# Routing chain, latents' weights, row fills and identity products of a decoder step on one core

## The chip, the core and the metric

The program runs on one core of a Trainium2 chip. The metric is the device time of one execution in microseconds (us), lower is better. A core has a matrix engine (TensorE, PE in the rows; PEld is its weight loading), a vector engine (VectorE, DVE), a scalar engine (ScalarE, ACT), a general one (GpSimd, POOL) and one that mainly issues DMAs (SyncE, SP). The engines run their own instruction lists and meet at semaphores. `DVEq`, `ACTq`, `SPq` and `POOLq` in a row mean that engine's own sequencer.

## The reference, cut to what matters

One inference step for 1024 prompt tokens and 64 sample tokens (8 batches of 8 steps) of width 1024, in float32, two layers. Layer 0 mixes by an mLSTM with matrix state, layer 1 by latent attention over a paged cache. Each is followed by a layer norm with a residual, and by a mixture of experts:

```
x = layer_norm(ALPHA * x + gate1 * mixer(x * (1 + scale1) + shift1))
h = x * (1 + scale2) + shift2
scores = sigmoid(h @ router_w); sel = scores + router_b    # 16 experts, 4 groups of 4
grp    = argmax over groups of the sum of the two largest sel
expert = the two largest of sel in that group; wts = scores there, normalised
order  = argsort(expert of all 2 * 1088 choices)           # blocks of 128 rows per expert, padded
y_block = (silu(xb @ w_gate[e]) * (xb @ w_up[e])) @ w_down[e]
x = layer_norm(ALPHA * x + gate2 * (weighted sum of the two rows of each token))
# after layer 0: kva = x @ w_kv_a -> the latents that layer 1 attends to; cq = h @ w_dq
```

## The kernel before, in words

The tokens are nine tiles of 128 rows (the last holds the 64 sample tokens). Products that need float32 accuracy are made of halves: an upper half, rounded by ACT, and a lower one, the rest, taken by DVE; three matmuls (upper x upper, upper weight's rest, lower input) go into one sum. An ordinary f32 matmul is used for small products, and transposes ("turns") are products with the identity.

The program is a row of stages, each its own block with a barrier of all engines at its end: `stage_front`, `stage_mlstm`, `stage_out_proj` of layer 0, `stage_experts` of layer 0, `stage_combine_latents` (adds the experts' rows, normalises, and projects to the latents), `stage_attend`, `stage_out_proj` and `stage_experts` of layer 1, `stage_combine`. Order within an engine is the order in which its code is written; nothing else schedules.

`stage_experts` first routes. On DVE, `choose` (L2230 to L2267) finds the group and the two experts of each token as one-hot masks `oh[0]`, `oh[1]` and adds them to `both`. PE then multiplies `both` by a triangle and by ones (L2060, L2061): each token's number among those of its tile, and each tile's totals. `count` on DVE (L2286 to L2339) carries the totals over the nine tiles, turns counts into blocks of 128 (at most 32 slots are used, so `SLOTS` rows of blocks exist), scans their ends in four doubling steps, gives each choice its place, and splits the place into slot and row one-hot masks (`hot_slot`, `hot_row`). PE multiplies them (L2066, 18 products of 32 columns): the sum is the number of the token in each row of each slot. DVE adds an offset (L2371, `tokens`), POOL gathers the first slot's 128 rows (L1973), PE turns them (L1997), ACT and DVE make the halves (L2097, L2188), and `gate(0, 0)` begins (L2005 to L2007). The tables that tell the loops which expert a slot has (L2344 to L2355) are also DVE's. After that, a loop over slots multiplies gate, up and down; SP loads an expert's three 2 MB weight pieces ahead, ACT and DVE split them, ACT stores each slot's 128 rows of results to `yrows` in DRAM.

At the end of layer 0's experts, SP goes through all 32 slots and copies rows of `h2` into each slot of `yrows` that no expert wrote (L1966; here six), since the next stage gathers from `yrows` and a place must hold numbers. `stage_combine_latents` then begins: SP loads four rows of norm and modulation vectors (L2654), a gate row and w_dq (L2657), ACT issues w_kv_a (L2803), POOL gathers the two rows of results for each token of tiles 0 and 1 (L2705). PE turns the vectors (L2719) and multiplies the raw weights by them (L2723, L2724, "bias"), ACT and DVE scale and split the weights (`upper`, `lower`; L2811, L2927), and PE projects tile by tile (L2751).

`stage_out_proj` multiplies the mixed rows by an output matrix, adds the residual, norms, stores `h2` tile by tile from SP (L1603, two buffers) and computes the router's logits.

## Time and profile before

| what | us |
|---|---|
| time, median of three runs | 2512.7 |
| lowest and highest of them | 2511.21, 2516.4 |
| the profiled execution's own time | 2516.43 |
| its span | 2514.5 |
| TensorE busy in the span | 2265.1 (90%) |
| VectorE, ScalarE, GpSimd busy | 1388.6, 1074.4, 344.8 |

Some stages begin at about (us from the span's start): mLSTM 400.1, experts of layer 0 683, latents 1207.6, attention 1353.6, output projection of layer 1 1837.9, experts of layer 1 1970. The rows shown further down come from the trace of the profiled execution. Its times count from the span's start, so they are compared with each other and with the span; the 1.9 us between span and own time lie outside. "Idle before" in brackets is the engine's idle time just before a row, and behind the arrow is what ended it. A matmul's end is modelled: the distance from one start to the next tells more than a row's own length. TensorE's granted clock is given as a share of its full 2.4 GHz, so 0.50 is its lower level, 1.2 GHz.

### The profile page before, as it was taken

The numbers are of one execution on the slowest core, as the hardware profiler recorded it, in microseconds if no ns is written. First come the engines' busy times: TensorE is split into PE (matmuls) and PEld (weight loads), VectorE is DVE, ScalarE is ACT, GpSimd is POOL, SyncE is SP. The second block draws the span as 40 slices with busy tenths as digits, with TensorE's granted clock in tenths as the row PEclk, the third lists the DMA queues.
The fourth block names the chain that finished last, engine by engine and source line by source line (L and its number), as shares of the span: only waits on it lengthen the run. The fifth ranks groups of instructions, "written<-read, shape, count | busy, mean of one in ns | idle before, by whom it ended". The sixth has DMA issues, their size and how long they took to land. (4 is left out here: it accounts for less than half of the span.)

```text
span 2514.5 us, 39240 instructions
## 1 busy us (share of the span) xinstructions
PE 2265.1 (90%) x11454; PEld 1664.5 (66%) x11454; DVE 1388.6 (55%) x2341; ACT 1074.4 (43%) x1830; POOL 344.8 (14%) x396
## 2 busy tenths in 40 slices
PE   7999997889669999999698999999989399999976
PEld 4766665667458888887486655656577287788851
DVE  4223303678766755764583344434369767755657
ACT  3211213641136645654343343544331256654645
POOL 0000002661011101110110433000000011100103
PEclk8999997999779999999899999999989599999985
DMA  7566655734258867784646644333351388866856
GB/s 276 176 215 217 211 198 150 212 132 136 70 179 296 318 220 272 280 288 159 223 154 198 203 142 143 92 96 98 95 210 43 131 282 315 312 241 219 318 201 220
DMA packets 194484, 499.26 MB, mean 199 GB/s; under 512 B 19345, under 2 KB 39282, under 8 KB 187889
## 3 DMA queue, kind: packets, MB, share of 16 engines
q1 hardware_dynamic: 164910, 403.86, 47.3%
q0 software_dynamic: 18416, 64.11, 7.3%
q10 hardware_dynamic: 11058, 30.06, 3.3%
q8 instruction: 52, 0.85, 0.1%
q14 instruction: 48, 0.39, 0.0%
HBM read 432.41 MB, written 68.70 MB: 199 GB/s over the span
## 5 line engine op out<-in xcount | busy, mean ns | idle before, releaser
L2174 DVE TENSOR_TENSOR e_wl<-e_raw,e_wh 128x1024 fp32r<-128x1024 f32 x384 | 452.2, 1221 | 115.9 <-ACT e_wh L2086 114.3
L2086 ACT CAST e_wh<-e_raw 128x1024 fp32r<-128x1024 f32 x384 | 379.2, 1047 | 87.5 <-DMA e_raw<-in_e_up 29.1
L2005 PE MATMUL e_psG<-e_wh,e_xh 128*128 128x512 f32 x784 | 322.7, 412 | 12.9 <-issue 7.7
L2007 PE MATMUL e_psG<-e_wh,e_xl 128*128 128x512 f32 x784 | 312.4, 399 | 0.0
L2006 PE MATMUL e_psG<-e_wl,e_xh 128*128 128x512 f32 x784 | 311.2, 397 | 0.0
L2005 PEld LDWEIGHTS e_psG<-e_wh,e_xh 128*128 128x128 f32 x784 | 149.3, 190 | 47.8 <-issue 13.4
L2007 PEld LDWEIGHTS e_psG<-e_wh,e_xl 128*128 128x128 f32 x784 | 148.7, 190 | 37.1
L2006 PEld LDWEIGHTS e_psG<-e_wl,e_xh 128*128 128x128 f32 x784 | 149.5, 191 | 31.7
L608 PE MATMUL in_ps<-in_w_upper,in_h_upper 128*128 128x512 f32 x384 | 155.3, 404 | 3.3 <-DVE in_h_lower L328 2.9
L2005 PE MATMUL e_psY<-e_wh,e_hh 128*128 128x512 f32 x392 | 155.4, 397 | 2.8 <-DVE e_hl L2197 2.8
L2007 PE MATMUL e_psY<-e_wh,e_hl 128*128 128x512 f32 x392 | 157.0, 401 | 0.0
L2006 PE MATMUL e_psY<-e_wl,e_hh 128*128 128x512 f32 x392 | 155.8, 397 | 0.0
L609 PE MATMUL in_ps<-in_w_lower,in_h_upper 128*128 128x512 f32 x384 | 150.5, 392 | 0.0
L610 PE MATMUL in_ps<-in_w_upper,in_h_lower 128*128 128x512 f32 x384 | 150.4, 392 | 0.0
L2188 DVE TENSOR_TENSOR e_xl<-e_psX,e_xh 128x512 fp32r<-128x512 f32 x98 | 67.2, 688 | 126.0 <-ACT e_xh L2097 126.0
L2097 ACT CAST e_xh<-e_psX 128x512 fp32r<-128x512 f32 x98 | 57.4, 588 | 169.8 <-PE e_psG L2007 130.2
L1973 POOL DMA_INDIRECT e_xg<-h,e_tok x47 | 68.9, 1466 | 398.9 <-PE e_psX L1997 398.9
L293 DVE TENSOR_TENSOR in_w_lower<-in_w_raw,in_w_upper 128x512 fp32r<-128x512 f32 x40 | 27.7, 692 | 173.2 <-ACT in_w_upper L287 172.5
L735 ACT ACTIVATE in_out<-in_ps 128x512 f32<-128x512 f32 (+1 forms) x54 | 32.2, 597 | 206.7 <-PE in_ps L610 202.1
L1624 PE MATMUL o_ps<-o_w_halves,o_mix_halves 128*128 128x512 f32 (+1 forms) x256 | 104.6, 409 | 16.3 <-DVE o_z L1777 7.6
L3564 ACT COPY x<-a_psP 128x512 f32<-128x512 f32 (+3 forms) x112 | 52.3, 497 | 127.7 <-PE a_psP L3411 117.6
L608 PEld LDWEIGHTS in_ps<-in_w_upper,in_h_upper 128*128 128x128 f32 x384 | 72.6, 189 | 48.1 <-ACT in_out L735 23.2
(605 smaller groups left out, 4394.8 us busy)
## 6 DMA issues: line engine op xcount, KB each, us to landing
e_raw<-in_e_gate SPq DMA_DIRECT2D x32, 2048.0 KB, 11.6
e_raw<-in_e_up SPq DMA_DIRECT2D x32, 2048.0 KB, 9.5
e_raw<-in_e_down SPq DMA_DIRECT2D x32, 2048.0 KB, 8.0
x<-in_ada_w SPq DMA_DIRECT2D x40, 1024.0 KB, 5.3
yrows<-e_y ACTq DMA_DIRECT2D x49, 512.0 KB, 6.3
x<-in_cache SPq DMA_DIRECT2D x64, 320.0 KB, 3.4
a_pages<-in_cache SPq DMA_DIRECT2D x64, 320.0 KB, 3.5
qkvo<-in_out SPq DMA_DIRECT2D x48, 256.0 KB
```

The lines of the kernel that those rows point to most:

```text
L608: T.matmul(dst, up, high[:, k, :], start=(k == 0), stop=False)
L609: T.matmul(dst, up, low[:, k, :], start=False, stop=False)
L610: mm = T.matmul(dst, lw, high[:, k, :], start=False, stop=(k == KD - 1))
L1624: T.matmul(dst, up, wh[k][:, cols], start=(k == 0), stop=False)
L1973: nc.gpsimd.indirect_dma_start(xg[:], None, g.h2, bass.IndirectOffsetOnAxis(rows, axis=0)).then_inc(s_x, 16)
L2005: T.matmul(out, upper[:, k, :], wh[:, z, cols], start=k == 0, stop=False)
L2006: T.matmul(out, upper[:, k, :], wl[:, z, cols], start=False, stop=False)
L2007: mm = T.matmul(out, lower[:, k, :], wh[:, z, cols], start=False, stop=k == PIECES * n - 1)
L2086: S.copy(wh[:, z, c * PC:(c + 1) * PC], raw[:, z, c * PC:(c + 1) * PC]).then_inc(s_hi[z], 1)
L2097: S.copy(xh[:, half * 4:half * 4 + 4, :], psX[:, half * 4:half * 4 + 4, :]).then_inc(s_xh, 1)
L2174: V.tensor_tensor(wl[:, z, at], raw[:, z, at], wh[:, z, at].bitcast(F32), ALU.subtract).then_inc(s_lo[z], 1)
L2188: V.tensor_tensor(xl[at], psX[at], xh[at].bitcast(F32), ALU.subtract).then_inc(s_xl, 1)
```

## The change

Four edits.

1. **Routing.** The group scores are the largest of six pair sums, made by three additions and one reduce. `both` becomes a tile of the split type with a zero tenth column block. Ten accumulating matmuls count: the first with the triangle without its diagonal over 160 columns, then nine with ones, each shifted by one tile (16 columns) more, so that PE does the carry over tiles and the tenth block holds the totals. The scan of ends is one product with a triangular mask (`upto`, made before the choices come) and one reduce. One step makes the places, and `marked_sums` takes both choices at once. `hot_slot` is built for both choices in one step, `hot_row` in three parts with a semaphore each. Tables, weights (`weigh`) and the slots' comparison (`full`) stand behind the tokens. Of the first gate's four pieces three are split before x and the fourth after.
2. **Latents' weights.** w_dq, w_kv_a, the four rows and the gate row are loaded by SP in `stage_experts` of layer 0, when DVE has split the last slot's weights (`s_split`), into the place of the experts' raw buffers. In the latents' stage the lower halves overwrite that place, so DVE's `lower(k)` also waits for bias product k (`s_braw`). SP's side loads there wait for the gather of tile 0, and POOL issues tile 1's gather when tile 0's has landed. ACT and DVE take three pieces before the first tile, in place of two.
3. **Row fills.** Instead of the loop behind the experts, SP fills the 15 slots from number 17 on (`FULL`, the fewest that can be used) with rows of the prompt during `stage_out_proj` of layer 0, after each h2 store.
4. **Identity products.** `keep_warm` multiplies the identity by itself, 128 columns in f32, into a sum that nobody reads: 14 times at the start of the mLSTM, 12 at the start of the output projection of layer 1, 8 at the latents' end, and in each layer's experts 11 ahead of the first turn and 3 behind it.

On PE, at the experts' start of layer 0, `e_psY` are the counts, `e_psH` the tokens' sums, `e_psX` the turned rows and `e_psG` the gate's sum. Before:

```order
L2060 MATMUL e_psY<-e_both,c_tri 128x144
L2061 MATMUL e_psY<-e_both,ones 128x144
L2066 MATMUL e_psH<-e_hot_slot,e_hot_row 128x32 x18
L1997 MATMUL e_psX<-c_ident,e_xg 128x128 x8
L2005 MATMUL e_psG<-e_wh,e_xh 128x512
```

The list of after, from the ninth of the ten counting matmuls on (the first has `e_before` and 160 columns, each further one `e_every` and 16 columns fewer):

```order
L2091 MATMUL e_psY<-e_both,e_every 128x32
L2091 MATMUL e_psY<-e_both,e_every 128x16
L2099 MATMUL e_psH<-e_hot_slot,e_hot_row 128x32 x18
L77 MATMUL e_psG<-c_ident 128x128 x11
L2025 MATMUL e_psX<-c_ident,e_xg 128x128 x8
L77 MATMUL e_psG<-c_ident 128x128 x3
L2033 MATMUL e_psG<-e_wh,e_xh 128x512
```

Two matmuls of the count became ten, and two groups of identity products stand around the turn.

On DVE, in the same place, from the first choice's `hot_row` to the tokens. Before:

```order
L2335 TENSOR_TENSOR e_hot_row<-e_counts,e_part_float 128x1152
L2338 TENSOR_TENSOR e_hot_slot<-e_hot_slot,e_counts 128x288
L2333 TENSOR_TENSOR e_hot_slot<-e_counts,e_part_float 128x288
L2335 TENSOR_TENSOR e_hot_row<-e_counts,e_part_float 128x1152
L2338 TENSOR_TENSOR e_hot_slot<-e_hot_slot,e_counts 128x288
L2271 TENSOR_TENSOR e_work<-e_scores,e_second 128x144
L2273 TENSOR_REDUCE weight<-e_work 128x9
L2277 TENSOR_TENSOR e_ws<-weight 128x9
L2279 RECIPROCAL e_ws<-e_ws 128x9
L2282 TENSOR_TENSOR weight<-weight,e_ws 128x9 x2
L2367 TENSOR_TENSOR e_full<-e_ends,c_count_up 128x560
L2371 TENSOR_SCALAR e_tokens<-e_psH 128x32
```

And after, from `hot_slot` on:

```order
L2358 TENSOR_TENSOR e_hot_slot<-e_counts,e_part_float 128x576
L2363 TENSOR_TENSOR e_hot_slot<-e_hot_slot,e_counts 128x288 x2
L1940 TENSOR_TENSOR e_hot_row<-e_counts,e_part_float 128x1152
L1940 TENSOR_TENSOR e_hot_row<-e_counts,e_part_float 128x640
L1940 TENSOR_TENSOR e_hot_row<-e_counts,e_part_float 128x512
L2394 TENSOR_SCALAR e_tokens<-e_psH 128x32
L2395 TENSOR_TENSOR e_full<-e_ends,c_count_up 128x560
```

The weights and the slots' comparison, which stood ahead of the tokens, now stand behind them; the scores of both choices are summed ahead of the count.

On SP, from the experts' end of layer 0 into the latents. Before:

```order
L1966 DMA yrows<-h 16x8192
L1965 UNCONDITIONAL_BRANCH
L1962 REGISTER_ALU
L1962 COMPARE_AND_BRANCH
L1845 UNCONDITIONAL_BRANCH
L2650 UNCONDITIONAL_BRANCH
L2654 DMA l_rows<-in_ln_g 8x128
L2654 DMA l_rows<-in_ln_b 8x128
L2654 DMA l_rows<-mods 8x128 x2
L65 DMA l_gate<-mods 128x1024
L2657 DMA l_raw<-in_w_dq 128x512 x8
```

After:

```order
L1992 DMA l_rows<-in_ln_g 8x128
L1992 DMA l_rows<-in_ln_b 8x128
L1992 DMA l_rows<-mods 8x128 x2
L1994 DMA l_raw<-in_w_dq 128x8x512
L1995 DMA l_raw<-in_w_kv_a 128x8x320
L66 DMA l_gate<-mods 128x1024
L1861 UNCONDITIONAL_BRANCH
L2680 UNCONDITIONAL_BRANCH
L2683 DMA l_gkv<-in_kv_norm_g 128x256
```

Everything down to the gate row now stands ahead of the barrier between the stages (the two branches), and no fill is left there.

The diff, cut to its core:

```diff
+FULL = 2 * N // P
+def keep_warm(T, g, dst, n):
+    for _ in range(n):
+        T.matmul(dst, g.ident[:], g.ident[:], start=True, stop=True, skip_group_check=True)
...
@@ stage_mlstm, PE
+            keep_warm(T, g, psN[:, 0, 0:P], 14)
             turn(0)
...
@@ stage_out_proj, SP and PE
                 sp.dma_start(g.h2[t * P:t * P + n, :], h2[0:n, t % 2, :]).then_inc(s_st[t % 2], 16)
+                first = FULL + 2 * t
+                if layer == 0 and first < SLOTS:
+                    more = min(2, SLOTS - first) * P
+                    sp.dma_start(g.yrows[first * P:first * P + more, :], g.x_prompt[0:more, :]).then_inc(s_fill, 16)
...
+            if layer == 0:
+                sp.wait_ge(s_fill, 16 * -(-(SLOTS - FULL) // 2))
...
+            if not EARLY:
+                keep_warm(T, g, psR[:, 0:P], 12)
...
@@ stage_experts, SP
             if layer == 0:
-                used = table(sp, g.slots_used, 0)
-                with sp.Fori(0, SLOTS) as b:
...
-                        sp.dma_start(g.yrows[bass.ds(b * P, P), :], g.h2[0:P, :]).then_inc(s_fill, 16)
...
-                sp.wait_ge(s_fill, 16 * SLOTS)
+                sp.wait_ge(s_split, 1)
...
+                    sp.dma_start(g.l_rows[j * KD:(j + 1) * KD, :], src.rearrange("o (k p) -> (o k) p", p=P)
+                                 ).then_inc(g.s_l_rows, 16)
+                sp.dma_start(g.l_raw[:, :, KVR + ROPE:], g.w_dq.rearrange("(k p) n -> p k n", p=P)).then_inc(g.s_l_raw, 16)
+                sp.dma_start(g.l_raw[:, :, 0:KVR + ROPE], g.w_kv_a.rearrange("(k p) n -> p k n", p=P)
+                             ).then_inc(g.s_l_raw, 16)
+                load_mods(sp, g, g.l_gate, 0, GATE2, False, g.s_l_gate)
...
@@ stage_experts, PE
-            T.matmul(psY[:, 0, 0:TILES * E], g.tri[:, 2, :], b2, start=True, stop=True)
-            T.matmul(psY[:, 1, 0:TILES * E], g.ones[:], b2, start=True, stop=True).then_inc(s_cnt, 1)
...
+            T.matmul(psY[:, 0, 0:(TILES + 1) * E], before[:], b2, start=True, stop=False)
+            for s in range(1, TILES + 1):
+                mm = T.matmul(psY[:, 0, s * E:(TILES + 1) * E], every[:], b2[:, 0:(TILES + 1 - s) * E],
+                              start=False, stop=(s == TILES))
+            mm.then_inc(s_cnt, 1)
+            pe.wait_ge(s_slot, 1)
+            for j, (k, lo, hi) in enumerate(((0, 0, TILES), (1, 0, 5), (1, 5, TILES))):
+                pe.wait_ge(s_row, j + 1)
+                for t in range(lo, hi):
...
             mm.then_inc(s_num, 1)
+            keep_warm(T, g, psG[:, 1, 0:P], 11)
             turn_x(0)
+            keep_warm(T, g, psG[:, 1, 0:P], 3)
             gate(0, 0)
...
@@ stage_experts, DVE
+                V.tensor_tensor(pr[:, :, :, 0:3], s4[:, :, :, 0:3], s4[:, :, :, 1:4], ALU.add)
+                V.tensor_tensor(pr[:, :, :, 3:5], s4[:, :, :, 0:2], s4[:, :, :, 2:4], ALU.add)
+                V.tensor_tensor(pr[:, :, :, 5], s4[:, :, :, 0], s4[:, :, :, 3], ALU.add)
+                v.drain()
+                V.tensor_reduce(gs[:], pr[:], AX, ALU.max)
...
-                for t in range(TILES):
-                    V.tensor_tensor(carry[:, t + 1, :], carry[:, t, :], tot[:, t, :], ALU.add)
-                    v.drain()
...
+                V.tensor_tensor(more[:], total.unsqueeze(2).broadcast_to([P, E, TILES]), least[:], ALU.is_gt)
...
+                V.tensor_tensor(summed[:], upto[:], blocks[:].unsqueeze(1).broadcast_to([P, E, E]), ALU.mult)
+                v.drain()
+                V.tensor_reduce(ends[:], summed[:], AX, ALU.add)
...
+                V.scalar_tensor_tensor(out=place[:], in0=tmp[:].unsqueeze(1).broadcast_to(sh3), scalar=float(P),
+                                       in1=counted, op0=ALU.mult, op1=ALU.add)
+                v.drain()
+                marked_sums(place, destf[:])
...
+            tables_of_counts()
             choose()
-            score(0)
-            a = count()
-            score(1)
-            weigh()
...
+            marked_sums(sc, g.weight[:])
+            count()
...
-            lower(GATE, 0)
+            tables()
+            lower(GATE, 0, range(3))
             lower_x(0, 0)
             lower_x(0, 1)
+            lower(GATE, 0, range(3, PIECES))
+            weigh()
+            v.drain()
             lower(UP, 0)
             slots(v, slot)
+            v.drain()
+            v.sem_inc(s_split, 1)
...
@@ stage_combine_latents: SP, POOL, PE, DVE
-            load_mods(sp, g, gate, 0, GATE2, False, s_gate)
-            for k in range(KD):
-                sp.dma_start(raw[:, k, KVA:], g.w_dq[k * P:(k + 1) * P, :]).then_inc(s_raw[k], 16)
+            sp.wait_ge(s_g[0], 32)
             sp.dma_start(gkv[:], g.kv_norm_g.broadcast_to([P, KVR])).then_inc(s_side, 16)
...
             gather(0)
+            po.wait_ge(s_g[0], 32)
             gather(1)
...
-            mm.then_inc(s_bsum, 1)
+                mm.then_inc(s_braw, 1)
...
             turn_latents(LAST)
+            keep_warm(T, g, psT[:, 0, :], 8)
...
                 v.wait_ge(s_up, k + 1)
+                v.wait_ge(s_braw, k + 1)
...
             lower(0)
             lower(1)
+            lower(2)
             gated(0)
             middle(0)
-            lower(2)
+            lower(3)
             offset(0)
-            lower(3)
+            lower(4)
             gated(1)
             lower_x(0, 0)
             lower_x(0, 1)
-            lower(4)
             lower(5)
```

## Rows read from the trace of the kernel before

**Rows 1.** PE's waits over the whole span: total us, times, longest.
```profile
PE e_psY L2060 <- DVEq L2267: 28.5, 2, 14.4
PE e_psH L2066 <- DVEq L2339: 23.2, 4, 11.5
PE e_psX L1997 <- DMA e_xg<-h,e_tokens: 10.4, 2, 5.3
```

**Rows 2.** Timeline of DVE in layer 0's routing: start, us, engine, line, operation, shapes.
```profile
687.23 0.27 DVE L2239 TENSOR_TENSOR e_pairs<-e_sel 128x108 f32<-128x108 f32 x1
...
689.01 0.19 DVE L2217 TENSOR_REDUCE e_mx<-e_gs 128x9 f32<-128x36 f32 x1
...
697.47 0.31 DVE L2286 COPY e_tot<-e_psY 128x144 f32<-128x144 f32 x1 [0.64 <-PE e_psY L2061]
...
704.08 0.31 DVE L2315 TENSOR_TENSOR e_work<-e_place,e_first 128x144 f32<-128x144 f32 x1
704.46 0.30 DVE L2317 TENSOR_REDUCE e_dest_float<-e_work 128x9 f32<-128x144 f32 x1
...
706.60 0.46 DVE L2333 TENSOR_TENSOR e_hot_slot<-e_counts,e_part_float 128x288 fp32r<-128x288 f32 x1
706.98 1.35 DVE L2335 TENSOR_TENSOR e_hot_row<-e_counts,e_part_float 128x1152 fp32r<-128x1152 f32 x1
...
713.63 0.19 DVE L2371 TENSOR_SCALAR e_tokens<-e_psH 128x32 int32<-128x32 f32 x1
...
716.21 4.63 DVE L2174 TENSOR_TENSOR e_wl<-e_raw,e_wh 128x1024 fp32r<-128x1024 f32 x4
```

**Rows 3.** Timeline of PE in the same stretch.
```profile
696.10 0.85 PE L2060 MATMUL e_psY<-e_both,c_tri 128*128 128x144 f32 x2 [14.45 <-DVEq L2267]
696.74 0.69 PE L2061 MATMUL e_psY<-e_both,ones 128*128 128x144 f32 x2
708.95 2.10 PE L2066 MATMUL e_psH<-e_hot_slot,e_hot_row 128*128 128x32 f32 x9 [11.52 <-DVEq L2339]
...
718.54 1.97 PE L1997 MATMUL e_psX<-c_ident,e_xg 128*128 128x128 f32 x8 [5.11 <-DMA e_xg<-h,e_tokens]
721.91 0.80 PE L2005 MATMUL e_psG<-e_wh,e_xh 128*128 128x512 f32 x1 [1.40 <-DVE e_xl L2188]
...
725.06 0.41 PE L2006 MATMUL e_psG<-e_wl,e_xh 128*128 128x512 f32 x1
...
729.05 1.03 PE L1997 MATMUL e_psX<-c_ident,e_xg 128*128 128x128 f32 x8
```

**Rows 4.** Timeline of PE and DVE at the latents' start.
```profile
1218.47 1.25 PE L2723 MATMUL l_psL<-l_raw,l_bias 128*33 128x320 f32 x2 [6.22 <-DMA l_raw<-in_w_dq]
...
1221.22 1.27 PE L2723 MATMUL l_psL<-l_raw,l_bias 128*33 128x320 f32 x2
...
1223.41 1.28 DVE L2938 SCALAR_TENSOR_TENSOR l_y<-l_y,weight 128x1024 f32<-128x1024 f32 x1
...
1235.62 0.41 PE L2751 MATMUL l_psK<-l_wkv_upper,l_x_upper 128*128 128x320 f32 x1 [2.24 <-DVE l_x_lower L2972]
```

**Rows 5.** The view of line 2705, POOL's gathers in the latents.
```profile
DMA to landing us min/median/max: 4.2/5.7/11.6
```

**Rows 6.** Timeline of PE at the output projection of layer 1.
```profile
1843.84 0.76 PE L1624 MATMUL o_ps<-o_w_halves,o_mix_halves 128*128 128x512 f32 x1 [7.54 <-DVE o_w_halves L1810]
...
1848.16 0.40 PE L1625 MATMUL o_ps<-o_w_halves,o_mix_halves 128*128 128x512 f32 x1
```

**Rows 7.** Timeline of PE at the starts of mLSTM and attention.
```profile
405.67 1.97 PE L1023 MATMUL o_ps<-c_ident,m_qk 128*128 128x128 f32 x8 [12.30 <-DMA m_qk<-qkvo]
...
1353.75 6.54 PE L3294 MATMUL a_psP<-x,cq_sample 128*64 128x256 f32 x46 [4.62 <-PEq L2590]
```

**Rows 8.** Windows: PE, PEld, DVE, ACT, POOL busy (instructions), granted clock, DMA share, GB/s.
```profile
415.00:430.00 15.00, 14.32 (x66) 11.69 (x67) 3.25 (x11) 5.58 (x15) 3.27 (x3) 0.50 1.03 332
600.00:650.00 50.00, 45.29 (x256) 36.01 (x255) 45.76 (x48) 7.25 (x18) 6.40 (x3) 0.93 0.10 42
```

More of the change, by code:

```diff
@@ L1854, in stage_experts @@
         PC = UNIT // PIECES
+        raw_at = -(-nc.sbuf_base // 32) * 32
         raw = sb("raw", [P, 3, UNIT])
@@ L1892, in stage_experts @@
         sc, sel, work = scratch("scores", sh3), scratch("sel", sh3), scratch("work", sh3)
-        oh = [scratch("first", sh3), scratch("second", sh3)]
+        chosen, marked = scratch("chosen", [P, 2, TILES, E]), scratch("marked", [P, 2, TILES, E])
+        oh = [chosen[:, k, :, :] for k in range(2)]
         gs, gm, gi = (scratch(n, [P, TILES, GROUPS]) for n in ("gs", "gm", "gi"))
-        pr = scratch("pairs", [P, TILES, GROUPS, 3])
+        pr = scratch("pairs", [P, TILES, GROUPS, 6])
         mx, ws = scratch("mx", [P, TILES]), scratch("ws", [P, TILES])
-        both, tot, place = scratch("both", sh3), scratch("tot", sh3), scratch("place", sh3)
-        carry = scratch("carry", [P, TILES + 1, E])
-        more = scratch("more", [P, E, TILES])
-        blocks, ends, tmp = scratch("blocks", [P, E]), scratch("ends", [P, 2, E]), scratch("start", [P, E])
+        both, place = scratch("both", [P, TILES + 1, E], F32R), scratch("place", sh3)
+        before, every = scratch("before", [P, P], F32R), scratch("every", [P, P], F32R)
+        more, least = scratch("more", [P, E, TILES]), scratch("least", [P, E, TILES])
+        upto, summed = scratch("upto", [P, E, E]), scratch("summed", [P, E, E])
+        blocks, ends, tmp = scratch("blocks", [P, E]), scratch("ends", [P, E]), scratch("start", [P, E])
         destf, desti = scratch("dest_float", [P, 2, TILES]), scratch("dest_whole", [P, 2, TILES], I32)
@@ L2137, in _ @@
             S.activation(sc[:], g.logits[:], ACT.Exp, scale=-1.0).then_inc(s_e, 1)
+            S.copy(before[:], g.tri[:, 2, :])
+            S.copy(every[:], g.ones[:])
+            act.drain()
+            act.sem_inc(s_low_tri, 1)
             upper(GATE, 0)
@@ L2226, in first_largest, with tables_of_counts @@
                 v.drain()
+            def tables_of_counts():
+                up = g.count_up[:, 0:E]
+                V.memset(both[:, TILES - 1:TILES + 1, :].bitcast(F32), 0.0)
+                V.tensor_copy(least[:], g.steps[:].unsqueeze(1).broadcast_to([P, E, TILES]))
+                V.tensor_tensor(upto[:], up.unsqueeze(2).broadcast_to([P, E, E]), up.unsqueeze(1).broadcast_to([P, E, E]),
+                                ALU.is_ge)
+                v.drain()
+                V.memset(least[:, 0, 0:1], -1.0)
             def choose():
@@ L2285, in count @@
                 v.wait_ge(s_cnt, 1)
-                V.tensor_copy(tot[:].rearrange("p t e -> p (t e)"), psY[:, 1, 0:TILES * E])
-                v.drain()
-                for t in range(TILES):
-                    V.tensor_tensor(carry[:, t + 1, :], carry[:, t, :], tot[:, t, :], ALU.add)
-                    v.drain()
-                V.tensor_tensor(more[:], carry[:, TILES, :].unsqueeze(2).broadcast_to([P, E, TILES]),
-                                g.steps[:].unsqueeze(1).broadcast_to([P, E, TILES]), ALU.is_gt)
-                V.tensor_tensor(place[:], carry[:, 0:TILES, :],
-                                psY[:, 0, 0:TILES * E].rearrange("p (t e) -> p t e", e=E), ALU.add)
+                counted = psY[:, 0, 0:TILES * E].rearrange("p (t e) -> p t e", e=E)
+                total = psY[:, 0, TILES * E:(TILES + 1) * E]
+                V.tensor_tensor(more[:], total.unsqueeze(2).broadcast_to([P, E, TILES]), least[:], ALU.is_gt)
                 v.drain()
```

164 lines of the change are left out of this document (74 added, 90 removed).

## The prediction

> **What bounds the kernel now.** I read the page's busy shares first: TensorE (PE) has by far the largest, so an edit of another engine counts only where PE waits for it. Then PE's waits, summed by what ended them [rows 1]: in each layer's routing PE stands idle about 14 us for the choices, 11.5 us for the places and 5.2 us for the first gather, some 31 us a layer. Then the timeline of one such routing, VectorE (DVE) and PE side by side [rows 2, 3]. Its chain is serial: choices (DVE), count (PE), places (DVE), hot rows (PE), the tokens' numbers (DVE), gather (DMA), turn (PE), split (DVE), first gate product. Whatever shortens a link moves all that follows. The same reading of the latents' start shows PE waiting 6.22 us for w_dq [rows 4], and DVE splits nothing before it has come. The last view is the granted clock beside the matmul rows: after each pause PE runs at its lower level (0.50, 1.2 GHz) until it has worked some us [rows 3, 6, 8].
>
> **Routing, per layer.**
> 1. Group scores. Before, 687.23 to 689.01 = 1.78 us [rows 2]. After: three TENSOR_TENSORs without a drain between them and one reduce over 216 elements. A step of 144 elements takes 0.38 to the next [rows 2], so about 0.6 for the three and 0.45 for the reduce: 0.7 saved. Building `both` in two parts, without the two memsets behind it, is worth another 0.1. Choices 0.8 earlier.
> 2. Count. Before, one f32 pair: from 696.10 [rows 3] to DVE's copy at 697.47 [rows 2] = 1.37 us. After: ten matmuls, each with its own weights. The nearest rows are the hot rows' products, about as narrow, at 2.10 / 9 = 0.233 each [rows 3]; ten are 2.3, and with a tail as before some 2.6: 1.2 later. Bounds: level (1.4, if ten narrow ones cost no more than the old pair) and 2.1 later (a tail of 1.2).
> 3. Places. Before, from that copy to the first hot_slot at 706.60: 9.1 us. After: eight steps of 16 to 288 elements. By 0.38 for 144 elements and 0.46 + 0.1 for 288 [rows 2] they come to 0.4 + 0.4 + 0.5 + 0.5 + 0.25 + 0.4 + 0.55 + 0.5, and with the memset and casts, unchanged (0.95), to 4.4 us. 4.7 saved.
> 4. Hot rows. hot_slot for both choices (576 elements, about 0.8, and two products of 0.46), then the first hot_row (1.35 [rows 2]): PE can start 7.5 us after the count, not 708.95 - 697.47 = 11.5. From there PE's 18 products, 2 x 2.10 [rows 3], end last, since DVE's next two parts follow after 0.8 and 0.6: tokens at 7.5 + 4.3 + 0.15 = 11.95 after the count, against 713.63 - 697.47 = 16.16. 4.2 saved.
> So the tokens are ready 0.8 - 1.2 + 4.2 = 3.8 us earlier, and the gather with them (from tokens to turn 718.54 - 713.63 = 4.91, a latency that the change leaves).
> 5. Behind the tokens DVE now has the slots' comparison (0.8, estimated from its 560 elements), the reduce and tables (716.21 - 713.63 = 2.6) and three splits of 4.63 / 4 [rows 2] ahead of the split of x: 6.9 to 7.1 us, and 0.65 later the gate can start. Before it was 721.91 - 713.63 = 8.28. DVE, not the gather, is late next, and the gate gains another 0.5.
> 6. Eleven identity products stand between the hot rows and the turn. The trace has no such f32 product of 128 columns; the nearest is the count's first, with 144: 696.74 - 696.10 = 0.64 at the lower clock, so 0.57 each, and 0.28 at the upper one (the turn halves likewise, 1.97 to 1.03 [rows 3]). All eleven at the lower clock are 6.3 us, and the turn is 1.2 late. But PE has then worked 4.2 us on the hot rows, and in [rows 3] the clock rises 3.15 us after the gate's first product, in [rows 6] 4.3 us after the projection's. I take it to rise among the first of them: they end before the gather lands. The gate's first seven intervals then take 7 x 0.235 (725.06 to 729.05 are 17 products) where they took 3.15: 1.5; I take 1.4, as a pause of a us before the gate stays.
> Sum 3.8 + 0.5 + 1.4 = 5.7 a layer (3.1 if the clock stays down and the turn is late, 6.5 at best); [rows 1] give the second layer the same waits, so 11.4.
>
> **Latents.** The loads go out when DVE has split the last slot, and PE's bias products need then only the turned rows: about 1209.6 (the stage's start, a turn of 32 columns, DVE's nine small steps) instead of 1218.47 [rows 4]. The first takes 1221.22 - 1218.47 = 2.75 us, half of that at the upper clock, and DVE's split k now waits for product k, whose operand it overwrites. So splits 0, 1 and 2 are done by 1217.4, rows 0 are gathered by 1215 (a median of 5.7 [rows 5]), and the first y is weighed there, not at 1223.41: 6.0 earlier. DVE's steps then keep their order, and the first projection follows near 1229.6 instead of 1235.62; one split fewer lies ahead of the next tile. The new wait on POOL (gather 1 goes out only when gather 0 has landed, about 1215 to 1217) puts y 1 at 1222 to 1224; DVE wants it at 1226. If it takes the 11.6 of [rows 5], that costs 2 to 3. I take 6.5, bounds 3 to 7.4. The earlier loads cost nothing: they take the place of six fills in the same stretch.
>
> **Output projections.** In layer 0 SP puts eight fills, 7.5 MB, between the h2 stores. DMA is busy there for 0.10 of the time [rows 8] and the stores are double buffered: nothing, and at most 1 us at the stage's end. In layer 1 twelve identity products take 12 x 0.57 = 6.8 at worst, and PE is idle for 7.54 there, part of it before the stage begins [rows 6]: with the clock up half-way all is hidden, and the first ten products, 4.32 us [rows 6], take 2.35: 1.9 gained (bounds 2.1, and 1.0 lost).
>
> **mLSTM's start and the latents' end.** Fourteen products from the stage's start, near 400.2, are 8.0 us at the lower clock, and the turn's data are there at 405.67 [rows 7]: 2.5 late at worst, 0.9 gained at best (1.97 to 1.03). With the clock up after 4 us they end near 406.4: I book 0.7 lost, and nothing gained, as the work that follows stayed at 0.50 however busy [rows 8]. The eight at the latents' end begin on a cold engine at 1353.75 - 4.62 = 1349.13 and end 4.6 later, at 1353.7, where the next stage's PE began at 1353.75 [rows 7]: 0.5 lost for the barrier (bounds 0 and 1).
>
> On that busy stretch a rule stands against the trace. [Rows 8] show PE busy for over 14 of 15 us at a granted clock of 0.50. The Trainium skill ("TensorE: Matmul & The Clock Gate", Part 1, What's actually happening) says that throttled is the default and activity releases it; the trace disagrees for this stretch. By the rule the fourteen products would have the turn and the scores at the upper clock and the term would be about 0; by the row it is the 0.7 lost.
>
> Sum: 11.4 + 6.5 + 1.9 - 0.7 - 0.5 = 18.6 us less. On the profiled execution (2516.43 us) that is 2497.8; it is the slowest of the three, and on their median of 2512.7 the sum gives **2494 us**.
>
> **Rivals.**
> A. The clock is not raised: identity products stay at the lower level. For it: the stretch of [rows 8], busy and low. Against it: [rows 3, 6], where work raises it in 3 to 4 us. Routing gives 2 x 3.1, latents 6.5, the projection loses 1.0, the mLSTM 2.5, the latents' end 0.8: 8.4 less, 2504.
> B. The fourteen products carry the upper clock through mLSTM's first 15 us, which then take about half (by the turn's 1.97 to 1.03): some 7 less than forecast, 2487. Against it: PE still waits several times on the way there.
> C. The latents' start doesn't move: the gathers, one behind the other, release DVE, not w_dq, and nothing of the 6.5 is left; with A's routing and delays 2 us remain: 2511.
> D. Slower: a run of small f32 products holds the lower level, as in [rows 8] for 15 us, so that 15 us of work behind each run lose half, 7.3 us, at the two gates, the projection and the attention: 29 us, with delays of 6.7 and gains without any clock term of 2 x 4.3 + 6.5 = 15.1: 2512.7 + 29 + 6.7 - 15.1 = 2533. Two such places decide (14.6 against the 8.4 left). Against it: [rows 3], where the clock rises soon after eight small turns.
>
> **How the numbers follow.** Forecast 0.62 (own range 2488 to 2501), A 0.19, B 0.08, C 0.05, D 0.06. A measurement of this kernel can tell 0.2%, 5 us, so 2507.7 to 2517.7 counts as no change. Faster: forecast, B and nearly all of A, 0.87; same: C and A's edge, 0.07; slower: D, 0.06. The range, from B's time to just beyond A's: 2486 to 2506.
>
> **What would show it.** In each routing PE's wait for the places near 7.5 us, tokens 14.5 us after the count's first product (before, 713.63 - 696.10 = 17.5), no wait of PE for the gather but identity rows in it, and the gate's first matmuls at the upper pitch; the w_dq wait gone and the first projection 22 instead of 28 us after that stage's start; layer 1's projection at the upper pitch from its first row. Wrong would be: gates that start at 0.63, identity rows that end after the gather has landed, or DVE waiting for y 1 in the latents.

## The result, and the profile after

| | before | changed |
|---|---|---|
| median, us | 2512.24 | 2491.11 |
| lowest and highest of five, us | 2507.56, 2516.4 | 2490.53, 2494.93 |
| profiled span, us | 2514.5 | 2488.5 |
| TensorE busy in the span, us | 2265.1 | 2278.4 |

Ratio 0.9917, 95% interval 0.9903 to 0.9931: 21 us faster, where 18.6 were forecast. The profiled spans differ by 26.0, as the profiled execution of before was the slowest of its five. Read by stage (each from the first DMA or gather that its code issues, `before` and `after` in us):

| stage | before | after | after less before |
|---|---|---|---|
| mLSTM and projection, layer 0 | 283.26 | 278.96 | -4.30 |
| experts, layer 0 | 524.87 | 516.97 | -7.90 |
| latents | 145.33 | 143.06 | -2.27 |
| attention | 484.32 | 482.95 | -1.37 |
| projection, layer 1 | 132.21 | 130.97 | -1.24 |
| experts, layer 1 | 476.64 | 467.09 | -9.55 |
| last stage, and the front | 467.87 | 468.50 | +0.63 |

TensorE's waits, over the whole span (total us, times, longest):

```profile
PE e_psY L2089 <- DVEq L2307: 25.7, 2, 12.9
...
PE e_psH L2099 <- DVE e_hot_row L1940: 15.6, 2, 7.8
...
PE l_psT L2759 <- ACT x L2856: 7.1, 1, 7.1
...
PE e_psX L2025 <- DMA e_xg<-h,e_tokens: 2.4, 2, 1.4
...
PE o_ps L1638 <- DVE o_w_halves L1826: 0.8, 2, 0.5
```
The waits for choices and places fell from 28.5 and 23.2 to 25.7 and 15.6 [rows 1]. The gather's is 2.4, since identity products stand in its time. A wait of 7.1 is new, in the latents.

PE's timeline in layer 0's routing (start, us, engine, line, operation, shapes; an f32 product has two records, so 22 are eleven):

```profile
690.81 0.50 PE L2089 MATMUL e_psY<-e_both,e_before 128*128 128x160 f32 x1 [12.88 <-DVEq L2307]
691.11 2.00 PE L2091 MATMUL e_psY<-e_both,e_every 128*128 128x144 f32 x9
700.87 4.00 PE L2099 MATMUL e_psH<-e_hot_slot,e_hot_row 128*128 128x32 f32 x18 [7.76 <-DVE e_hot_row L1940]
704.71 4.45 PE L77 MATMUL e_psG<-c_ident 128*128 128x128 f32 x22
710.21 1.09 PE L2025 MATMUL e_psX<-c_ident,e_xg 128*128 128x128 f32 x8 [1.05 <-DMA e_xg<-h,e_tokens]
711.14 0.83 PE L77 MATMUL e_psG<-c_ident 128*128 128x128 f32 x6
712.71 0.50 PE L2033 MATMUL e_psG<-e_wh,e_xh 128*128 128x512 f32 x1 [0.73 <-DVE e_xl L2227]
713.05 0.40 PE L2034 MATMUL e_psG<-e_wl,e_xh 128*128 128x512 f32 x1
...
718.42 1.03 PE L2025 MATMUL e_psX<-c_ident,e_xg 128*128 128x128 f32 x8
```
DVE's in the same stretch:

```profile
693.15 0.31 DVE L2332 TENSOR_TENSOR e_more<-e_psY,e_least 128x144 f32<-128x144 f32 x1 [1.31 <-PE e_psY L2091]
...
697.59 0.76 DVE L2358 TENSOR_TENSOR e_hot_slot<-e_counts,e_part_float 128x576 fp32r<-128x576 f32 x1
...
704.90 0.19 DVE L2394 TENSOR_SCALAR e_tokens<-e_psH 128x32 int32<-128x32 f32 x1 [2.84 <-PE e_psH L2099]
...
708.32 3.50 DVE L2213 TENSOR_TENSOR e_wl<-e_raw,e_wh 128x1024 fp32r<-128x1024 f32 x3
711.96 1.29 DVE L2227 TENSOR_TENSOR e_xl<-e_psX,e_xh 128x512 fp32r<-128x512 f32 x2
```
The stage began at 679.03, before at 683.37, so times are compared after taking these away. Choices 11.78 after the start, not 12.73; the count 693.15 - 690.81 = 2.34, not 1.37; from there to hot_slot 4.44, not 9.13; tokens 704.90 - 693.15 = 11.75 later, not 16.16 [rows 2, 3]. The first gate product has 0.50, and the next 0.40, in place of 0.80 and the long run at the lower pitch (the wider distance from one start to the next at 1.2 GHz) that [rows 3] begin. The second turn comes 39.39 after the start, not 45.68: 6.3 us gained, 6.4 in layer 1 by the same rows.

The latents' start, with ACT's rows:

```profile
1197.53 1.28 PE L2749 MATMUL l_psL<-l_raw,l_bias 128*33 128x320 f32 x2 [1.89 <-DVEq L2947]
...
1204.27 1.15 POOL L2730 DMA_INDIRECT l_y<-yrows,dest  x1 [0.30 <-issue]
...
1205.63 0.71 ACT L2837 ACTIVATE l_wq_upper<-l_raw,l_gain 128x512 fp32r<-128x512 f32 x1
...
1206.21 1.28 DVE L2964 SCALAR_TENSOR_TENSOR l_y<-l_y,weight 128x1024 f32<-128x1024 f32 x1
...
1214.56 1.15 ACT L2844 ACTIVATE l_y<-l_y,weight 128x1024 f32<-128x1024 f32 x1 [8.22 <-DMA l_y<-yrows,dest]
...
1218.90 1.97 PE L2759 MATMUL l_psT<-c_ident,x 128*128 128x128 f32 x8 [7.15 <-ACT x L2856]
...
1222.23 0.63 PE L2777 MATMUL l_psK<-l_wkv_upper,l_x_upper 128*128 128x320 f32 x1 [1.37 <-DVE l_x_lower L2998]
```
The bias products begin 1.5 us after the first gather's issue (1196.00), not 10.2 (1218.47 of [rows 4], less 1208.24), and tile 0's y is weighed at 1206.21. But then ACT stands still for 8.22 us, for the rows of tile 1, and the first projection comes 26.2 after that issue; before it was 27.4.

### The profile page after: what moved, and what is told of

The parts are those of the page before. It is cut to its first block and busy times, and to the rows that moved or that the text cites. A ratio compares the mean times of both kernels' runs of the same rounds, so it can differ in the third digit from the quotient of the medians.

```text
span 2488.5 us, 39195 instructions
## 1 busy us (share of the span) xinstructions
PE 2278.4 (92%) x11590; PEld 1679.6 (67%) x11590; DVE 1376.3 (55%) x2293; ACT 1076.2 (43%) x1834; POOL 331.4 (13%) x396
## 5 line engine op out<-in xcount | busy, mean ns | idle before, releaser
L2121 ACT CAST e_wh<-e_raw 128x1024 fp32r<-128x1024 f32 x384 | 379.7, 1048 | 76.4 <-DMA e_raw<-in_e_gate 22.4
L2001 POOL DMA_INDIRECT e_xg<-h,e_tok x47 | 60.5, 1287 | 407.4 <-PE e_psX L2025 407.4
L615 PEld LDWEIGHTS in_ps<-in_w_upper,in_h_upper 128*128 128x128 f32 x384 | 72.6, 189 | 47.9 <-ACT in_out L742 23.2
```

The source lines that it names most:

```text
L615: T.matmul(dst, up, high[:, k, :], start=(k == 0), stop=False)
L2001: nc.gpsimd.indirect_dma_start(xg[:], None, g.h2, bass.IndirectOffsetOnAxis(rows, axis=0)).then_inc(s_x, 16)
L2121: S.copy(wh[:, z, c * PC:(c + 1) * PC], raw[:, z, c * PC:(c + 1) * PC]).then_inc(s_hi[z], 1)
```

## The experiments

Each run was timed in rounds with the kernel before; the ratio is to that. From here on "stage" is a length in the profile, measured as in the table. In the fourteen profiles attention, which no edit but the eight products touches, lies between 479.5 and 488.5 us, and that swing is in every total. Most runs with a repair differ from the changed kernel (0.9903 to 0.9931) by less than the intervals tell, so what is read of them rests on stages and rows; routing's rows repeat to 0.4 us.

**No identity products.**

```diff
-    for _ in range(n):
+    for _ in range(0):
```

> The changed kernel without any of the identity products. Theory 1 (the products raise TensorE's clock ahead of real work): the stretch from the mLSTM's start to the experts of layer 0 goes back from 278.96 us (changed kernel) toward 283.26 (before), the gates start with rows of 0.63 us again and each experts stage grows by about 2.3 us (turn 0.9, gate 1.4), the output projection of layer 1 by 1.2; attention and latents keep their lengths; in all some 10 us slower than the changed kernel, near 2501. Rival: what mLSTM and the layer-0 projection gained came from elsewhere (DMA timing, the fills), the stretch stays at 279, and only the gates and the projection lose: 5 to 6 us, near 2497.

2501.95 us, ratio 0.9954 (0.9940 to 0.9969). The experts' stages are 2.4 and 2.8 longer than the changed kernel's, the projection 1.1, mLSTM with its projection 281.11. PE at the first gate:

```profile
714.35 1.97 PE L2025 MATMUL e_psX<-c_ident,e_xg 128*128 128x128 f32 x8 [5.30 <-DMA e_xg<-h,e_tokens]
717.72 0.79 PE L2033 MATMUL e_psG<-e_wh,e_xh 128*128 128x512 f32 x1 [1.40 <-DVE e_xl L2227]
718.31 0.63 PE L2034 MATMUL e_psG<-e_wl,e_xh 128*128 128x512 f32 x1
```
Turn and gate are at the lower clock again, as in [rows 3]; the second turn is 41.88 after the start, so the products give 2.5 a layer, and routing alone 3.8. Theory 1 holds at the gates. In the projection the eleventh product starts 10.32 us after that stage's start, as before (10.27), where the changed kernel has 8.34; of the stage's 1.1, though, profiles with the twelve products give anything from 0 to 2 (130.2 to 132.3 us). The mLSTM lies between the theory and the rival.

**Identity products only**, in the kernel before.

```diff
+            keep_warm(T, g, psN[:, 0, 0:P], 14)
             turn(0)
...
+            keep_warm(T, g, psG[:, 1, 0:P], 11)
             turn_x(0)
+            keep_warm(T, g, psG[:, 1, 0:P], 3)
...
```

> The kernel before with all the identity products and nothing else. Theory 1: mLSTM and layer-0 projection 4 us shorter (279 in place of 283.3), each experts stage 2.3 shorter, the layer-1 projection 1.2 shorter, near 2502 in all (2512 before). Rival: the same places gain only at the gates and the projection, near 2506; or the products delay the first turn, since places and choices still come late, and the experts gain nothing, near 2507.

2508.77 us, ratio 0.9984 (0.9972 to 0.9997): 4 us, less than either expectation. Second turns at 43.84 and 43.95, 1.8 gained a layer; the projection 0.7. The mLSTM with its projection took 284.00, nothing gained, though the granted clock from 415 to 430 us was 0.77, not 0.50. PE's rows say why:

```profile
400.26 5.50 PE L76 MATMUL o_ps<-c_ident 128*128 128x128 f32 x28 [6.79 <-PEq L84]
...
413.20 2.34 PE L1059 MATMUL m_psU<-m_va,m_kw 128*64 128x129 f32 x16 [4.21 <-DMA m_va<-qkvo]
433.50 1.20 PE L1092 MATMUL o_ps<-m_va,m_ex 128*128 128x129 f32 x4 [4.47 <-DMA m_Cs<-in_state]
```
PE, faster here, waits 4.21 us for values, 1.52 for queries and 4.47 for states that are still on their way from DRAM.

**No wait between the gathers.**

```diff
             gather(0)
-            po.wait_ge(s_g[0], 32)
             gather(1)
```

> The changed kernel without GpSimd's wait between the gathers of tile 0 and tile 1 in the latents. Theory 2 (the second gather, issued late and landed 9 us after its issue, holds ScalarE's list, and with it the first tile's normalisation): TensorE's wait of 7.15 us for the first normalised tile falls below 2, the first projection comes 20 to 22 us after the stage's start in place of 26.9, the latents' stage takes 137 to 139 us in place of 143.06, near 2486. Rival: both gathers share the DMA engines, so tile 0's rows land later by what tile 1's gain, and the stage stays near 143, the time near 2491.

2487.37 us, ratio 0.9903 (0.9886 to 0.9920); latents 138.94, as theory 2 said (attention was 479.5, the shortest of all). ACT in that stretch:

```profile
1205.23 1.15 ACT L2843 ACTIVATE l_y<-l_y,weight 128x1024 f32<-128x1024 f32 x1 [0.90 <-DMA l_y<-yrows,dest]
...
1208.88 1.15 ACT L2843 ACTIVATE l_y<-l_y,weight 128x1024 f32<-128x1024 f32 x1
...
1216.49 1.24 ACT L2855 ACTIVATE x<-x,l_off,l_sd 128x1024 f32<-128x1024 f32 x1 [1.54 <-DVE l_off L2992]
```
Tile 1's rows are there when ACT comes to them. The first projection is 22.4 after the first gather's issue, in place of 26.2. That is later than the theory had it, and TensorE still waits 3.37 us for the first normalised tile, not under 2.

**Side loads behind the second gather**, the wait between the gathers left in.

```diff
-            sp.wait_ge(s_g[0], 32)
+            sp.wait_ge(s_g[1], 32)
```

> The changed kernel with SyncE's side loads of the latents held until tile 1's gather has landed, not tile 0's. Theory 3 (the side loads slow the second gather): tile 1's rows land 5 to 6 us after their gather's last issue, in place of 9, the stage shrinks by 3 to 4 us to some 139.5, near 2488. Rival: the gather's length is its own (its rows lie all over the result buffer), nothing changes there, and the side loads come later: 143 or more, 2491 to 2494.

2491.14 us, ratio 0.9910 (0.9895 to 0.9926); latents 140.15 (attention was 485.57 in this profile). ACT's row:

```profile
1214.22 1.15 ACT L2844 ACTIVATE l_y<-l_y,weight 128x1024 f32<-128x1024 f32 x1 [3.20 <-DMA l_y<-yrows,dest]
```
The second gather's last issue ended at 1209.9, so its rows land in 4.3 us, where the changed kernel's took 9.1 with the side loads beside them (1214.56 against 1205.42). Tile 2's gather, which now has the side loads beside it, takes 10.6 (1228.39 against 1217.79). Theory 3 holds for the landing and, a little short, for the stage; the total did not move.

**Order of ACT's and DVE's lists**, wait and side loads left in.

```diff
# ACT
-            for k in range(3, 5):
-                upper(k)
-            first(1)
-            for k in range(5, 6):
+            for k in range(3, 6):
                 upper(k)
             deviation(0)
             normalise_x(0)
             copy_turned(0, 0)
             copy_turned(0, 1)
+            first(1)
# DVE
-            gated(1)
+            lower(5)
             lower_x(0, 0)
             lower_x(0, 1)
-            lower(5)
+            gated(1)
             middle(1)
```

> The changed kernel, GpSimd's wait and the side loads as they are, with ScalarE's weighting of tile 1 moved behind the copies of the turned tile 0, and VectorE's weighting of tile 1 behind the split of tile 0. Theory 2a (the late gather costs by standing ahead of tile 0's normalisation in ScalarE's list): the first projection comes near 21.5 us after the stage's start in place of 26.2, and the stage takes near 139, as without the wait. Rival 2b (what the late gather delays is VectorE's own chain, which goes on with tile 1 when it has landed, some 19 us after the start): the first projection is earlier all the same, but TensorE then waits for tile 1, and the stage takes 141.5 to 143.

2491.12 us, ratio 0.9908 (0.9889 to 0.9926); latents 139.45 (attention 485.83). PE:

```profile
1214.23 1.39 PE L2759 MATMUL l_psT<-c_ident,x 128*128 128x128 f32 x8 [3.38 <-ACT x L2856]
1216.29 0.63 PE L2777 MATMUL l_psK<-l_wkv_upper,l_x_upper 128*128 128x320 f32 x1 [0.67 <-DVE l_x_lower L2996]
...
1227.20 0.66 PE L2759 MATMUL l_psT<-c_ident,x 128*128 128x128 f32 x4 [1.40 <-ACT x L2856]
```
The first projection is 20.0 after the first gather's issue and the wait for tile 1's x only 1.40. Theory 2a: the late rows cost because they stood ahead of tile 0 in ACT's list. The total stayed at 2491.

**Both gathers at once, side loads behind both.**

```diff
             sp.wait_ge(s_g[0], 32)
+            sp.wait_ge(s_g[1], 32)
...
-            po.wait_ge(s_g[0], 32)
```

> The changed kernel without GpSimd's wait between the gathers, and with the side loads held until both gathers have landed. If the landing of tile 1's rows is all that the latents' start lacks, both tiles' rows land within 7 us of the stage's start and the stage takes 137 to 139 us (138.9 without the wait alone, 140.2 with the held loads alone), the time is near 2486. Rival: with the rows there, the bias products and splits (VectorE and TensorE) set the start, so this adds nothing to the run without the wait, 138.5 to 139.5; or the side loads now come late for tile 0's norm and the stage is longer than 140.

2488.9 us, ratio 0.9900 (0.9882 to 0.9919); latents 139.12, first projection at 22.3. The rival, in that nothing comes beyond the run without the wait: PE waits 3.38 us for tile 0's normalised x and 2.24 for its split.

**24 products ahead of the turn.**

```diff
-            keep_warm(T, g, psG[:, 1, 0:P], 11)
+            keep_warm(T, g, psG[:, 1, 0:P], 24)
```

> The changed kernel with 24 instead of 11 identity products ahead of the first turn in both experts stages. Theory (they cost nothing while the gather is under way, and their full length beyond it): 11 take 4.1 to 4.5 us and end 1.1 to 1.4 us before the rows land; 13 more at the upper level take 13 x 0.285 = 3.7, so the turn is 2.4 us late, the gate (which waits for VectorE until 7.8 us after the tokens) about 1.9, in each layer: 3.8 slower in all, 2495. Rival: there is more slack, the gate starts where it did and the time stays near 2491.

2495.35 us, ratio 0.9925 (0.9908 to 0.9943):

```profile
703.21 7.20 PE L77 MATMUL e_psG<-c_ident 128*128 128x128 f32 x48
710.24 1.04 PE L2025 MATMUL e_psX<-c_ident,e_xg 128*128 128x128 f32 x8
...
712.68 0.51 PE L2033 MATMUL e_psG<-e_wh,e_xh 128*128 128x512 f32 x1 [0.73 <-DVE e_xl L2227]
```
The rows of x were there before the products ended, and the gate began 35.15 after the stage's start, not 33.68: 1.5 a layer. The cover has an end, a little later than I had worked out (1.9). The total is 4.2 longer by the medians, of which these rows explain 3.0.

**4 products ahead of the turn.**

```diff
-            keep_warm(T, g, psG[:, 1, 0:P], 11)
+            keep_warm(T, g, psG[:, 1, 0:P], 4)
```

> The changed kernel with 4 instead of 11 identity products ahead of the first turn in both experts stages. Theory: they end some 3.5 us before the rows land, the engine pauses, and turn and gate run at the lower clock as in the run with none: turn 1.97, second turn 41 to 42 us after the stage's start in place of 39.4, 2.5 us per layer and 2496 in all. Rival: the hot rows and four products have raised the clock and a pause of 3.5 us doesn't lower it (or lowers it only briefly): second turn at 39.4 to 40, 2491 to 2492.

2493.82 us, ratio 0.9921 (0.9907 to 0.9934):

```profile
708.82 2.05 PE L77 MATMUL e_psG<-c_ident 128*128 128x128 f32 x8
714.25 1.97 PE L2025 MATMUL e_psX<-c_ident,e_xg 128*128 128x128 f32 x8 [3.38 <-DMA e_xg<-h,e_tokens]
716.02 1.49 PE L77 MATMUL e_psG<-c_ident 128*128 128x128 f32 x6
```
The four take 0.51 each, where eleven take 0.40 and 24 take 0.30: they ran at the lower level throughout, and the clock had not risen when the pause of 3.38 came. So this run does not show what such a pause does to a raised clock. The turn is at the lower clock, and the three products behind it too. The second turns come at 40.90 and, in layer 1, 40.22, between eleven products (39.39) and none (41.88).

**Fills where they were**, behind the latents' loads on SP, and none in the projection.

```diff
                 load_mods(sp, g, g.l_gate, 0, GATE2, False, g.s_l_gate)
+                used = table(sp, g.slots_used, 0)
+                with sp.Fori(0, SLOTS) as b:
+                    with sp.If(used > b):
+                        sp.sem_inc(s_fill, 16)
+                    with sp.Else():
+                        sp.dma_start(g.yrows[bass.ds(b * P, P), :], g.h2[0:P, :]).then_inc(s_fill, 16)
+                    sp.drain()
+                sp.wait_ge(s_fill, 16 * SLOTS)
```

> The changed kernel with the fills of unused slots where they were before, behind the experts of layer 0 on SyncE (here after the latents' loads), and none in the layer-0 projection. Prediction: neither place costs anything: experts of layer 0 at 517 to 520 us, the stretch from the mLSTM to the experts at 279 to 281, the time within 2 us of the changed kernel's 2491. Rival: the fills, behind the 3.75 MB of the latents' loads, land after the last store of results and hold the barrier: experts of layer 0 2 to 5 us longer.

2512.17 us, ratio 0.9992 (0.9981 to 1.0004): all of the gain gone, and both expectations missed: the experts of layer 0 take 534.53 us, 17.6 longer than in the changed kernel. SP and ACT at the experts' end:

```profile
1177.45 6.74 SPq L66 DMA_DIRECT2D l_gate<-mods  x1
...
1195.44 0.34 ACTq L2152 DMA_DIRECT2D yrows<-e_y  x1
1202.91 8.70 SPq L1997 DMA_DIRECT2D yrows<-h  x6
...
1217.13 0.30 ACT L2832 CAST l_ones<-ones 33x128 fp32r<-33x128 f32 x1 [21.91 <-PEq L1855]
```
The projection's length is the same without the fills (119.3 us here, 117.8 to 119.5 with them), so they cost nothing there. At the experts' end SP walks through the used slots first (1184.2 to 1202.9, some 0.7 us a slot), and then fills; the last rows of results had gone at 1195.44. In the kernel before:

```profile
1189.89 8.70 SPq L1966 DMA_DIRECT2D yrows<-h  x6
...
1203.94 0.34 ACTq L2114 DMA_DIRECT2D yrows<-e_y  x1
```
There SP was free for this from 1158 on, when its last expert load was issued, and the fills were out before the last rows of results; now the latents' loads keep it until 1184. The run shows the order loads, then fills. The loop ahead of the loads, in the 24 us between SP's last expert load (1151) and the first of the latents' (1175), was not tried.

**No products at the mLSTM's start and the latents' end.**

```diff
-            keep_warm(T, g, psN[:, 0, 0:P], 14)
...
-            keep_warm(T, g, psT[:, 0, :], 8)
```

> The changed kernel without the 14 identity products at the mLSTM's start and the 8 at the latents' end; those of the experts and the layer-1 projection stay. Profiled mLSTM stages so far took 157.1 to 165.9 us with the fourteen and 161.8 and 163.1 without. Theory: what the higher clock gives there is mostly waited away for m_va and m_Cs, so the stage takes 160 to 164 and the time stays within 3 us of 2491. Rival: they give the 3.7 us that the first two profiles show, 163 and near 2495.

2494.05 us, ratio 0.9916 (0.9903 to 0.9930). The mLSTM, from its first load to the layer-0 projection's first matmul, took 162.8 here, and 163.1 and 161.8 in the other two profiles without the fourteen; with them and the rest of the change 157.1 to 163.4 in ten profiles, 160.5 on average, and 165.9 with the products alone. Some 2 us may be theirs; neither this spread nor the totals show it.

**All three repairs of the latents, without the eight products.**

```diff
-            po.wait_ge(s_g[0], 32)
...
+            sp.wait_ge(s_g[1], 32)
...
+            first(1)     # ACT, behind copy_turned(0, 1)
...
+            gated(1)     # DVE, behind lower_x(0, 1)
...
-            keep_warm(T, g, psT[:, 0, :], 8)
```

> The changed kernel with all three repairs of the latents' start (no wait between the gathers, side loads behind both, ScalarE's and VectorE's tile 1 behind tile 0's turn and split), and without the eight identity products at the latents' end. Theory: the repairs take away one and the same delay, so they don't add: the first projection 20.6 us after the stage's start in place of 22.9 (gathers and loads alone) and the stage 137 to 139 us, the time 2485 to 2488. Rival: they add, 135 us and 2483. The eight products are expected to matter nowhere: attention's first score product 9.1 to 9.3 us after that stage's start, as with them.

2488.0 us, ratio 0.9892 (0.9877 to 0.9907), against 0.9917 (0.9903 to 0.9931) of the changed kernel: the intervals still overlap, so it is likely the faster one, by 3 us (medians) to 6 (ratios), and not shown to be. Latents 138.44: they do not add. Attention's first score product comes 10.0 after the stage's start, later than expected: over all profiles 9.1 to 10.0 in the five without the eight products, and 7.9 to 9.5 in the nine with them. Less than 1 us may be theirs.

**Ten products in the latents' pause**, added to that.

```diff
                 mm.then_inc(s_braw, 1)
+            keep_warm(T, g, psT[:, 0, :], 10)
```

> As the run with the three repairs, with ten identity products behind the latents' bias products, in TensorE's pause of some 3.4 us before the first turn. Theory: the turn takes 1.09 us and the first projections run at the upper pitch from their first row, 1 to 2 us less in the stage. Rival: the pause was too short to lower the clock for long, VectorE's splits 5 to 7 or tile 1 set the pace, and the stage keeps its length within 0.5 us.

2493.23 us, ratio 0.9914 (0.9899 to 0.9929); latents 139.32, the turn 1.10 instead of 1.70, the first projections at the upper pitch (0.41 and 0.30, not 0.63 and 0.47), the stage not shorter: the rival. The clock there is not what limits.

## Why the prediction was right

**Routing: right, step by step.** Choices 0.95 earlier (0.8 forecast), count 0.97 later (1.2), places and hot rows 4.41 earlier (4.2), the gate, now held by DVE, 0.47 more (0.5), the gate's products 1.43 (1.4): 6.3 against 5.7 a layer. The run without products and the run with nothing else split it: 3.8 for the chain and 2.5 for the clock (1.8 in the kernel before, alone). The clock rose among the last of the eleven products, not among the first as I took it (0.40 each in the mean, and 0.51 for the four of the run with four). This did no harm: even all at the lower level eleven take 5.04 us (products alone, layer 1), not 6.3, and end before the rows land. So the forecast's bound with a turn 1.2 late was priced too low; with the clock up, 24 of them do make it late, by 1.5.

**Latents: wrong in size, and in what is late next.** The term was 6.5, bounds 3 to 7.4; the profile shows 2.3. The failed step is "DVE wants it at 1226": I asked when DVE needs tile 1's rows and not when ACT does. ACT's `first(1)` stands ahead of `deviation(0)`; its list came to it at 1206.3, some 7 us before the point that I had named (1226, less the 12.2 us by which the stage came earlier), and everything of tile 0 stood behind it. I had bounded the landing with 11.6 us and priced it at 2 to 3; 9.1 us after its last issue it cost 4. So one of the signs that I had named failed: the first projection came 26.9 us after that stage's start (1222.23 less 1195.36, where PE leaves the barrier), not 22. Three repairs, each alone, bring the stage to 139 to 140, near 6 less than before, as the term said; the six profiles with the change and none of the repairs lie at 141.3 to 144.3.

**The projection of layer 1: right in kind, 1.2 for 1.9 in the stage.** PE's rows there:

```profile
1822.04 5.46 PE L77 MATMUL o_psR<-c_ident 128*128 128x128 f32 x24 [1.66 <-PEq L3104]
1827.98 0.47 PE L1638 MATMUL o_ps<-o_w_halves,o_mix_halves 128*128 128x512 f32 x1 [0.48 <-DVE o_w_halves L1826]
```
Products until 1827.5 and all matmuls at the upper pitch: the eleventh starts 1.9 earlier in the stage than before, as the term said. PE then waits 0.8 in all for the weights' halves, which DVE makes in 1.25 us a piece, and a part is lost again.

**mLSTM: the loss that I booked did not come, and a gain is not shown.** I booked 0.7 lost and nothing gained, as "the work that follows stayed at 0.50 however busy". The products and the turn behind them:

```profile
400.11 5.51 PE L77 MATMUL o_ps<-c_ident 128*128 128x128 f32 x28 [6.79 <-PEq L85]
405.45 1.04 PE L1030 MATMUL o_ps<-c_ident,m_qk 128*128 128x128 f32 x8
```
They end near 405.5, not 406.4, and the turn takes 1.04 us, not 1.97. It begins 5.38 us after the stage's start; before it was 5.56, and 4.19 and 5.27 in the two other runs without the fourteen. The window that [rows 8] show at 0.50, in the changed kernel, in the run with no product, and in the run with the side loads behind, which has the fourteen:

```profile
415.00:430.00 15.00, 11.81 (x88) 8.95 (x88) 4.37 (x23) 10.20 (x27) 4.90 (x7) 0.84 1.00 327
415.00:430.00 15.00, 13.71 (x63) 11.08 (x64) 3.25 (x9) 5.58 (x15) 3.27 (x3) 0.50 1.04 302
415.00:430.00 15.00, 13.92 (x68) 11.29 (x69) 4.14 (x14) 6.06 (x16) 3.26 (x3) 0.55 1.05 316
```
Of the eleven profiles with the fourteen, eight have 0.77 to 0.89 there and three 0.54 to 0.59; the three without have 0.50. By this the Trainium skill's rule that activity releases the throttled default ("TensorE: Matmul & The Clock Gate", Part 1, What's actually happening) agrees with the changed kernel's rows, and with most of the others, where I took the row of before against it. What decides between 0.55 and 0.84 stays open. The stage's length does not follow that clock: the three slow windows go with 160.9 to 161.1 us, and two fast ones (0.85, 0.86) with 163.4 and 163.3. Rival B priced the same work at 7; in the first profile 3.7 came of it, in the mean about 2, which is less than the spread. That m_va, m_qk and m_Cs come no sooner is the likely cause, by the waits in the run with the products alone.

**Fills: nothing, as forecast, but not for the reason given.** I wrote that the earlier loads merely take the place of six fills. The run with the fills put back shows that what counts is their place in SP's list: behind the latents' loads, the walk over the slots (18.7 us) and the fills (8.7) took all that the change gains. Whether they could have stayed there ahead of the loads is open.

**The rest.** The eight products at the latents' end, 0.5 lost in the forecast, rather give up to 1 us at attention's start; it is below what the totals tell. In the profiles, the experts of layer 1 are another 3.2 us shorter behind the routing: three slots of before's profile took 18.95, 19.30 and 19.10 where the others take 18.11, and the run with the products alone has none so long. The experts of layer 0 are another 1.6 shorter: in before's profile 20.06 us lie between the last two stores of results, in the changed kernel's 18.50; seven of the runs above, which have the change's experts, lie at 19.9 to 20.1 again. Both come and go from one execution to the next and don't belong to the change.

So the total was right partly by compensation, which is luck: 4 too much for the latents, 1.2 too little for routing, and up to 3 too little for the mLSTM. The terms as measured (12.7, 2.3, 1.2 and about 2) come to 18 of the 21; the other 3 have no stage, and attention alone swings by more. Rival A fell (rows of 0.40 at the gates). D fell too: in the changed kernel nothing behind the products at the gates and the projection stayed low, and the mLSTM's window was low before as well. C's landing was real, but took 4 us, not 6.5. C had also been priced with A's delays, which have nothing to do with the latents: by itself it took 6.5 from the sum, which gives 2501, inside the range.

## What to carry to other kernels

When work is moved earlier, follow every in-order list to the place where the moved result, or the one that comes after it, is awaited: the engine that waits first decides, not the one that uses it last. A move that looks free may need another one (the fills, for the loads in front of them), so price edits in the order in which they use an engine's list. Products that only raise the clock pay where the engine would stand idle until the data come: four ended before the clock had risen, eleven sufficed, and 24 delayed the turn.

## What the runs showed of the hardware

An SP loop over 26 used slots that only counts took 18.7 us (fills where they were). The rows of a tile in the latents landed 4.3 us after the end of their last gather's issue with the side loads held back, and 9.1 and 10.6 with the 21 side loads beside it. The f32 identity products raise the clock: eleven take 4.45 us in the changed kernel (4.03 to 5.04 over all profiles), the first of them at the lower level, and the turn behind them takes 1.09 us; behind four, which take 2.05, it takes 1.97. In the same stretch of the mLSTM (415 to 430 us), with the same fourteen products ahead and the same code up to there, the granted clock was 0.84 in the changed kernel's profile and 0.55 in that of the run with the side loads behind.
